# Two head groups, alternating column halves, two more weight slots and later maxima in a two-block transformer kernel on eight cores

## The chip, the cores and the metric

The kernel runs on one Trainium2 chip, as one program on its 8 NeuronCores. Each core has a tensor engine (PE; its weight loads are listed as PEld), a vector engine (DVE), a scalar engine (ACT), GpSimd (POOL) and a sync engine (SP), which here issues most DMAs. The cores do not talk to each other. The metric is the device time of one execution in microseconds, that of the slowest core. Lower is better.

## The reference

The input is one sequence of 512 tokens with 1024 channels. Two blocks follow each other.

The first block is a hybrid layer: forgetting attention (8 heads), stick-breaking attention (4 heads) and a multi-scale pool, then an output projection and a residual.

The second block has two layers. Layer 0 mixes with a chunkwise mLSTM (4 heads of 256 value channels), layer 1 with attention over a window of 128 tokens. That attention has 16 query heads, 4 key and value heads and a learned sink for each head:

```python
    # swa_sink_attention: q, shared k and v with a partial rope, band of 128 keys
    sink = sinks.astype(jnp.float32).reshape(A_KV_HEADS, A_GROUP)[None, None, :, :, None]
    m = jnp.maximum(jnp.max(scores, axis=-1), sink)
    e = jnp.exp(scores - m[..., None])
    probs = e / (jnp.sum(e, axis=-1) + jnp.exp(sink - m))[..., None]
    out = jnp.einsum('bnkgqs,bnskd->bnqkgd', probs.astype(x.dtype), vb).reshape(B, S, D_MODEL)
    return out @ w_o + b_o
...
        x = layer_norm(DEEPNORM_ALPHA * x + mix, mix_ln_g[i], mix_ln_b[i])
        x = layer_norm(DEEPNORM_ALPHA * x + squared_relu_mlp(x, mlp_w_up[i], mlp_w_down[i]), mlp_ln_g[i], mlp_ln_b[i])
        x = x + jax.nn.sigmoid(x @ ple_w_gate[i] + ple_b_gate[i]) * (p[i] @ ple_w_proj[i])
```

The MLP is 4096 wide. All arithmetic is float32 in and out.

## The kernel before

Each core computes the last 64 tokens of its own prefix ("own"), padded to 512 slots, and what these tokens depend on. The first block and the mLSTM are computed over 512 slots, as far as they are needed. From the mLSTM's output projection (`out2`) on, only 192 tokens remain: the 64 own ones and the 128 before them ("back"), which layer 1 needs as keys and values. After the keys and values (`kv3`) only the 64 own tokens are left.

**Rounds.** From `out2` on every weight matrix is a round of blocks of 128 x 1024 floats: `out2` 8 blocks, four `up` rounds of 8, `down` 32, `proj` 2, `gate` 8, then `q3` 8, `kv3` 4, `out3` 8 and again `up`, `down`, `proj`, `gate`. `own_blocks` multiplies the own tokens by a block in plain f32: two matmuls, one for each half of the output columns. The 64 tokens of the first half take array columns (and PSUM partitions) 0 to 63, those of the second half columns 64 to 127. Each f32 matmul is two passes in the trace, so a block is four. `back_blocks` multiplies the back tokens by split weights (high and low part, made by ACT and DVE).

**Ring.** Weights come in pairs of blocks (1 MB) through a ring of slots. `ring()` gives each pair the slot that is free first: nine slots from the start, five more (`RING_LAST`) when `kv3` is done, `MIXED` when `out2` is done, two (`RING_MORE`) when `down0` is done. SP issues the pairs in order; at each it waits until the slot's last reader is done, so one late slot holds all later pairs.

**Residual.** `own_residual` adds alpha times the own tokens to the sums of `out2`, `down0`, `out3` and `down1` by eight matmuls of 128 columns with alpha times the identity. Tile k goes to array half k // 4: first four for half 0, then four for half 1.

**mLSTM decays.** While `qk2` (8 tiles) runs on PE, ACT and DVE work out the gates in rows of 4 partitions (`memory_gates`), which ends with the row maxima in three bf16 parts (`PARTS_B`). After the last tile of `qk2`, `memory_columns` turns rows to columns, and `spread_maxima(0)` and `(1)` spread the maxima of two heads over PSUM; they wait for `PARTS_B`. Then come the value products `v2a` (4 weight blocks, each with two of the eight k tiles, for four token tiles in banks 1, 2, 3, 0) with `spread_maxima(2)` and `(3)` behind block 1. ACT turns the spread maxima into decays. The last tile of `qk2` lies in bank 3; ACT reads it (line 2124) after the column copies.

**Window attention.** `window_attention` exists on PE, ACT and DVE. Head row i (two heads, one on each half u of the partitions) has r = i // 4 and c = i % 4; r picks the row half of the query and key tiles. PE computes scores head row by head row, two 64 x 64 tiles with a 128 x 128 mask matmul behind each; DVE takes the maxima of four head rows at once (`masked`), ACT their exponentials, DVE the shares (`shared`). PE turns the probabilities, ACT and DVE copy them back (`PT_BACK`, `PT_OWN`), PE weighs the values (lines 1575 and 1577), DVE copies the result (`MT`) and `out3` follows, with the bias and the residual multiplied in while PE waits for the shares. Order within a core is set by each engine's program and by semaphores alone.

Of the kernel before, what the change touches and what calls it, by code (L numbers as in the profile page):

```python
# [35 lines left out]
SCORE3_BANKS = (0, 1, 3, 4)  # L36
# [121 lines left out]
def constant_columns(core):  # L158
# [17 lines left out]
    for g in range(M_HEADS):  # L176
# [4 lines left out]
        "head_mean": (r // HD == c // HD) / HD,   # L181
# [7 lines left out]
        "swap": (r + OWN) % P == c, "alpha": ALPHA * np.eye(P), "freq": np.broadcast_to(freq, (P, half)),  # L189
# [13 lines left out]
FIRST_CONSTANTS = 3 * P  # L203

# [25 lines left out]
def build(nc, x, weights, gate_weights, wide_weights, constants, params, positions, ple_in, bias_rows, out):  # L230
    with ExitStack() as ctx:
# [19 lines left out]
        SQ = sb("SQ", [P, 2, T])  # L251
        MEAN = sb("MEAN", [P, T])
        MIX = sb("MIX", [P, 2, T])
# [76 lines left out]
        with ExitStack() as sub:  # L330
# [3 lines left out]
            PT_BACK, PT_OWN = sb("PT_BACK", [P, 2, 2, 4, OWN], F32, sub), sb("PT_OWN", [P, 2, 2, 4, OWN], F32, sub)  # L334
# [30 lines left out]
        g_in = sem("g_in")  # L365
# [12 lines left out]
        stats_done, sd_ready = sem("stats_done"), sem("sd_ready")  # L378
        rstd_cols, rstd_ready = sem("rstd_cols"), sem("rstd_ready")
# [269 lines left out]

        def scores3(i):  # L650

            return PS[:, SCORE3_BANKS[i // 2], i % 2 * SEEN:(i % 2 + 1) * SEEN]

# [8 lines left out]
        def _(sp):  # L662
            sp.dma_start(W_raw[:, 0, :], weights[0]).then_inc(w_in[0], 16)
            sp.dma_start(PARAM[:, 0:KD], params[:, 0:KD]).then_inc(g_in, 16)
# [16 lines left out]
            for pair, (slot, use, free_at, handed_over) in enumerate(RING_PLACES):  # L681
# [4 lines left out]
                if free_at and handed_over:  # L686
# [49 lines left out]
        def _(pe):  # L736
# [147 lines left out]
            def spread_rstd(n):  # L884
                pe.wait_ge(rstd_cols, n + 1)
                spread_columns(RSTD_AT, 6).then_inc(rstd_ready, 1)

            def raw_product():
# [40 lines left out]
                for i in range(1, ph.tiles):  # L929
# [4 lines left out]
                    for k in range(KD):  # L934
# [5 lines left out]
                        if i == 3 and k == 3:  # L940
                            spread_rstd(0)
                    done.then_inc(block_done, 1)
                    if i == 2:
                        pe.wait_ge(c_in, 32)
                        pe.wait_ge(sq_added, KD - 1)
                        norm_columns(SQSUM, 5).then_inc(stats_done, 1)
# [338 lines left out]
            def own_residual(r, x_t, first=False):  # L1285

                for k in range(KD):
# [254 lines left out]
            def window_attention():  # L1542
# [3 lines left out]
                for i in range(Q_HEADS // 2):  # L1546
                    r, c = divmod(i, 4)
                    rows = slice(r * HD, r * HD + HD)
                    if i // 2 == 2:
                        pe.wait_ge(*own_taken("kv3"))  # L1550
                        pe.wait_ge(*back_taken("kv3"))
                    for u in range(2):
                        mm = pe.matmul(PS[u * OWN:(u + 1) * OWN, SCORE3_BANKS[i // 2], i % 2 * SEEN:(i % 2 + 1) * SEEN],
                                       QT[rows, c, u * OWN:(u + 1) * OWN], KT[rows, u, :], start=i % 2 == 0, stop=False,
                                       skip_group_check=True)
                    mm = pe.matmul(PS[:, SCORE3_BANKS[i // 2], i % 2 * SEEN:(i % 2 + 1) * SEEN], IDENT_B[:], WINDOW_MASK_B[:],
                                   start=False, stop=True, skip_group_check=True)
                    if i % 4 == 3:
                        mm.then_inc(scored3, 1)
                bias_own("out3", 2, 0)  # L1560
                own_residual(ROUNDS["out3"], own_tokens)
                for r in range(2):
                    pe.wait_ge(shared3, r + 1)
                    for c in range(4):
                        pe.transpose(PS[:, 5 - r, c * P:c * P + P], S3[:, 4 * r + c, 0:P], const("ident"))
                    for c in range(4):
                        mm = pe.transpose(PS[0:OWN, 6 + r, c * P:c * P + P], S3[:, 4 * r + c, P:SEEN], const("ident"))
                    mm.then_inc(probs_turned, 1)
                for r in range(2):
                    pe.wait_ge(probs_own, 2 + r)  # L1570
                    if r:
                        pe.wait_ge(probs_back, 1)
                    for u in range(2):
                        out, v = PS[r * HD:r * HD + HD, u, 0:4 * OWN], slice((2 * u + r) * HD, (2 * u + r + 1) * HD)
                        pe.matmul(out, KV_BACK[:, v], PT_BACK[:, r, u].rearrange("p c q -> p (c q)"), start=True,
                                  stop=False, skip_group_check=True)
                        mm = pe.matmul(out, KV_OWN[0:OWN, v], PT_OWN[0:OWN, r, u].rearrange("p c q -> p (c q)"), start=False,
                                       stop=True, skip_group_check=True)
                        if r:
                            mm.then_inc(weighed3, 1)  # L1580
                own_blocks("out3", whole("out3"), lambda k: MT[:, k, :], lambda k: pe.wait_ge(mt_ready, k // 4 + 1), opened=True)
# [68 lines left out]
        def _(act):  # L1650
# [39 lines left out]
            def first_norm():  # L1690
# [3 lines left out]
                act.wait_ge(g_in, 16)  # L1694
                for k in range(KD):
                    if k % (KD // X_PARTS) == 0:
                        act.wait_ge(x_in[k // (KD // X_PARTS)], 16)
# [7 lines left out]
                act.wait_ge(stats_done, 1)  # L1705
                act.activation(SMALL[:, RSTD_AT:RSTD_AT + NT], PS[:, 5, 0:NT], ACT.Sqrt, bias=EPS_COL[:, 0:1]).then_inc(sd_ready, 1)
# [344 lines left out]
            def window_attention():  # L2051
# [8 lines left out]
                for r in range(2):  # L2060
                    act.wait_ge(maxed3, r + 1)
                    for i in range(4 * r, 4 * r + 4):
# [3 lines left out]
                    act.wait_ge(sinks_less, r + 1)  # L2066
                    act.activation(SOFT[:, 3, 4 * r:4 * r + 4], SOFT[:, 3, 4 * r:4 * r + 4], ACT.Exp).then_inc(sinks_in, 1)
                for r in range(2):
                    act.wait_ge(probs_turned, r + 1)
                    if r == 0:  # L2070
                        act.activation(PT_BACK[:, r].rearrange("p u c q -> p c u q"),
                                       PS[:, 5, :].rearrange("p (c u q) -> p c u q", c=4, u=2), ACT.Copy).then_inc(probs_own, 1)
                    act.activation(PT_OWN[0:OWN, r].rearrange("p u c q -> p c u q"),
                                   PS[0:OWN, 6 + r, :].rearrange("p (c u q) -> p c u q", c=4, u=2),
                                   ACT.Copy).then_inc(probs_own, 1)
# [115 lines left out]
        def _(dve):  # L2191
# [55 lines left out]
            def reciprocal_columns(n):  # L2247
                rstd = SMALL[:, RSTD_AT:RSTD_AT + NT]
                dve.wait_ge(sd_ready, n + 1)
# [724 lines left out]
```

## Time and profile before

| what | value |
|---|---|
| median of 3 runs | 766.72 us (765.6 to 767.17) |
| profiled execution, device time | 767.61 us |
| its span on the slowest core (core 5) | 765.3 us |
| spans of the 8 cores | 759.1 to 765.3 us |
| mean granted TensorE clock of a core | 0.977 to 0.986 |
| PE busy on core 5 | 741.8 us, 97% of the span |
| DVE, ACT, POOL busy | 47%, 40%, 31% |
| read from HBM | 128.91 MB, 169 GB/s over the span |

Times in the profile count from the span's start on core 5, in microseconds. "PEclk" is the granted share of the TensorE clock: 1.00 is 2.4 GHz, 0.50 is 1.2 GHz. A chain row gives start, length and the work that the end of the program hangs on at that time. The 2.3 us between the span and the device time lie around the program.

### The profile page before, as it was taken

Reading aid. Unit: us, or ns where it says so; the run is one execution under the profiler, and the core shown is the slowest. Engines: PE = TensorE matmul, PEld = TensorE weight load, DVE = VectorE, ACT = ScalarE, POOL = GpSimd, SP = SyncE. Lnnn points to the kernel's source line nnn. Section 1 sums busy time; section 2 is a strip of 40 time slices with the busy share of each in tenths; the row PEclk is TensorE's granted clock in tenths of the full one; section 3 lists DMA queues with packets and bytes.
Section 4 is the critical chain, followed back from the end, with each engine's and each line's share of the span. In section 5 each row is a group of like instructions: output and inputs, shape, how many; then the busy total and the mean of one; then the engine's idle time right before and its main releaser. Section 6 shows DMA issues by size and latency. Waiting matters only on the chain.

```text
span 765.3 us, 9624 instructions; the slowest of 8 cores (759.1 to 765.3 us)
## 1 busy us (share of the span) xinstructions
PE 741.8 (97%) x3800; PEld 514.4 (67%) x3800; DVE 361.2 (47%) x503; ACT 302.5 (40%) x565; POOL 237.7 (31%) x194
## 2 busy tenths in 40 slices
PE   6999999999999999979999999999999999989996
PEld 4888888766877887868898666666666464623332
DVE  3374877156468215910006687664556663320002
ACT  4113252266588005132212476664555672211101
POOL 3877557610334665966772000000000000000000
PEclk7999999999999999989999999999999999899999
DMA  8432232210011222332369666655666859599993
GB/s 233 180 131 84 84 108 85 102 39 2 29 56 62 83 90 76 110 111 83 104 221 332 197 232 231 202 213 215 220 221 220 259 191 316 175 343 322 344 347 135
DMA packets 24418, 129.84 MB, mean 170 GB/s; under 512 B 3971, under 2 KB 4659, under 8 KB 12979
## 3 DMA queue, kind: packets, MB, share of 16 engines
q1 hardware_dynamic: 23552, 127.00, 48.5%
q10 hardware_dynamic: 822, 2.23, 1.0%
q8 instruction: 30, 0.49, 0.3%
q14 instruction: 14, 0.11, 0.1%
HBM read 128.91 MB, written 0.26 MB: 169 GB/s over the span
## 4 chain that ended last, share of the span: by engine, by line
PE 89%; DVE 5%; ACT 4%; DMA 1%; issue 0%; SPq 0%; DVEq 0%
PE PS L1260 20%; PE PS L1245 15%; PE PS L811 5%; PE PS L813 5%; PE PS L812 5%; PE PS L851 3%; PE PS L853 3%; PE PS L852 3%; PE PS L939 2%; PE PS L1187 2%; DMA X<-in_x 1%; PE PS L937 1%; PE PS L938 1%; PE PS L989 1%; PE PS L974 1%; PE PS L1012 1%
## 5 line engine op out<-in xcount | busy, mean ns | idle before, releaser
L714 POOL TENSOR_TENSOR W_lo<-W_raw,W_hi 128x1024 fp32r<-128x1024 f32 x61 | 153.4, 2514 | 5.1
L811 PE MATMUL PS<-A_hi,W_hi 128*128 128x512 f32 (+1 forms) x256 | 92.5, 361 | 0.9 <-POOL W_lo L714 0.8
L812 PE MATMUL PS<-A_hi,W_lo 128*128 128x512 f32 (+1 forms) x256 | 92.0, 359 | 0.0
L813 PE MATMUL PS<-A_lo,W_hi 128*128 128x512 f32 (+1 forms) x256 | 92.0, 359 | 0.0
L711 POOL TENSOR_TENSOR HOLD<-HOLD 1x1 f32<-1x1 f32 x61 | 15.7, 257 | 160.1 <-PE PS L1060 63.5
L712 POOL TENSOR_SCALAR W_hi<-W_raw 128x1024 fp32r<-128x1024 f32 x61 | 63.7, 1045 | 0.0
L2564 DVE TENSOR_TENSOR WB_lo<-RING_OWN,WB_hi 128x1024 fp32r<-128x1024 f32 x42 | 50.8, 1223 | 17.3 <-ACT WB_hi L1933 15.1
L811 PEld LDWEIGHTS PS<-A_hi,W_hi 128*128 128x128 f32 x256 | 48.3, 189 | 9.9 <-issue 2.0
L813 PEld LDWEIGHTS PS<-A_lo,W_hi 128*128 128x128 f32 x256 | 48.3, 189 | 7.3
L812 PEld LDWEIGHTS PS<-A_hi,W_lo 128*128 128x128 f32 x256 | 48.4, 189 | 7.1
L1933 ACT ACTIVATE WB_hi<-RING_OWN 128x1024 fp32r<-128x1024 f32 x42 | 43.8, 1043 | 0.0
L2511 DVE SCALAR_TENSOR_TENSOR DEC<-PS,DEC 128x896 f32<-128x896 f32 x4 | 4.4, 1092 | 72.7 <-PE PS L1176 72.7
L851 PE MATMUL PS<-W_hi,A_hi 128*128 128x512 f32 x96 | 38.3, 399 | 0.0
L1260 PE MATMUL PS<-RING_OWN,XT 128*64 128x512 f32 x160 | 37.8, 611 | 0.5 <-issue 0.5
L852 PE MATMUL PS<-W_lo,A_hi 128*128 128x512 f32 x96 | 37.9, 395 | 0.0
L853 PE MATMUL PS<-W_hi,A_lo 128*128 128x512 f32 x96 | 37.8, 394 | 0.0
L2322 DVE RECIPROCAL PS<-MIX 128x512 f32<-128x512 f32 x8 | 26.9, 3356 | 17.4 <-ACT MIX L1721 17.4
L1670 ACT ACTIVATE HOLD_ACT<-HOLD_ACT 1x1 f32<-1x1 f32 x84 | 16.8, 200 | 45.6 <-PE PS L1245 45.5
L2564 DVE TENSOR_TENSOR WB_lo<-RING_LATE,WB_hi 128x1024 fp32r<-128x1024 f32 x24 | 28.8, 1222 | 12.1 <-ACT WB_hi L1933 10.8
L1245 PE MATMUL PS<-WB_hi,XB_hi 128*128 128x512 f32 x96 | 31.6, 410 | 0.6 <-DVE WB_lo L2564 0.6
L1245 PE MATMUL PS<-WB_lo,XB_hi 128*128 128x512 f32 x96 | 30.5, 400 | 0.0
L1245 PE MATMUL PS<-WB_hi,XB_lo 128*128 128x512 f32 x96 | 30.2, 397 | 0.0
(433 smaller groups left out, 1470.3 us busy)
## 6 DMA issues: line engine op xcount, KB each, us to landing
RING_OWN<-in_wide_weights SPq DMA_DIRECT2D x38, 1024.0 KB, 6.8
W_raw<-in_weights SPq DMA_DIRECT2D x61, 512.0 KB, 3.3
RING_LATE<-in_wide_weights SPq DMA_DIRECT2D x21, 1024.0 KB, 9.0
RING_LAST<-in_wide_weights SPq DMA_DIRECT2D x10, 1024.0 KB, 15.6
W_raw<-in_wide_weights SPq DMA_DIRECT2D x7, 1024.0 KB, 7.3
MIXED<-in_wide_weights SPq DMA_DIRECT2D x6, 1024.0 KB, 7.5
RING_MORE<-in_wide_weights SPq DMA_DIRECT2D x6, 1024.0 KB, 13.8
X<-in_x SPq DMA_DIRECT2D x4, 512.0 KB, 10.3
```

What stands on the lines that cost most here:

```text
L712: pool.tensor_scalar(W_hi[:, s, :], W_raw[:, r, :], 1.0, 1.0, ALU.mult, ALU.mult).then_inc(w_hi, 1)
L714: pool.tensor_tensor(W_lo[:, s, :], W_raw[:, r, :], W_hi[:, s, :].bitcast(F32), ALU.subtract).then_inc(w_lo, 1)
L811: pe.matmul(PS[:, bank, at], W_hi[:, slot, w], hi[:, kk, at], start=first, stop=False)
L812: pe.matmul(PS[:, bank, at], W_lo[:, slot, w], hi[:, kk, at], start=False, stop=False)
L813: done = pe.matmul(PS[:, bank, at], W_hi[:, slot, w], lo[:, kk, at], start=False, stop=last)
L851: pe.matmul(out, A_hi[:, k, tokens], W_hi[:, slot, w], start=k == 0, stop=False)
L852: pe.matmul(out, A_hi[:, k, tokens], W_lo[:, slot, w], start=False, stop=False)
L853: return pe.matmul(out, A_lo[:, k, tokens], W_hi[:, slot, w], start=False, stop=k == KD - 1)
L1245: done = pe.matmul(PS[:, bank, :], tokens, w[:, at], start=first and n == 0, stop=last and n == 2, skip_group_check=True)
L1260: done = pe.matmul(PS[h * OWN:(h + 1) * OWN, r.banks[2], :], own(k), w[:, h * T:(h + 1) * T], start=first, stop=last, skip_group_check=True)
L1933: act.activation(WB_hi[:, slot, :], raw, ACT.Copy).then_inc(wide_hi, 1)
L2564: dve.tensor_tensor(WB_lo[:, i % W_SLOTS, :], wide_raw(n), WB_hi[:, i % W_SLOTS, :].bitcast(F32), ALU.subtract).then_inc(wide_split, 1)
```

## The change

1. **Maxima.** `spread_maxima(0)` and `(1)` move from the end of `qk2` to behind block 0 of `v2a`, `(2)` and `(3)` from behind block 1 to behind block 2.
2. **Residual.** `own_residual` takes its tiles in the order 0, 4, 1, 5, 2, 6, 3, 7, in all four places.
3. **Attention.** The head rows are taken in two groups g by j instead of by r: group g holds rows 4r + 2g + j. PE first issues the scores of a group, for each j the four 64 x 64 tiles of r and u, then its four masks. Scores with different r go to different PSUM banks. The probabilities are turned by group; ACT copies both `PT_BACK` halves and DVE both `PT_OWN` halves. The value products alternate between the two array halves, with 128 columns each in place of 256. `MT` is filled by group, and `out3` waits for the second group from its third block on.
4. **Ring.** Two more slots: the second half of `X` (free after the first back block of `out2`) and four fifths of a new tile `ROOM`, which now holds `MIX`, `MEAN` and `SQ` (free when the gated embedding is added to the back tokens, `embedded` 3). For that, the bias rows move from `X` into constants that are no longer needed.
5. **Semaphores.** `g_in` is merged into `x_in[0]`, and four of the first norm into `rstd_step`, with the same order of steps.

```diff
-                if i == 7:
-                    spread_maxima(0)
-                    spread_maxima(1)
             def later_decays(b):
-                if b == 1:
-                    spread_maxima(2)
-                    spread_maxima(3)
+                if b in (0, 2):
+                    spread_maxima(b)
+                    spread_maxima(b + 1)
...
             def own_residual(r, x_t, first=False):
-                for k in range(KD):
+                for k in (0, 4, 1, 5, 2, 6, 3, 7):
...
+    free_at += [ROUNDS["out2"].first + 1, ROUNDS["kv3"].last - 1]
+        RING += [X[:, 4:8, :].rearrange("p k t -> p (k t)"), ROOM[:, 0:4, :].rearrange("p k t -> p (k t)")]
-        BIAS = X[0:BIAS_ROWS[-1] + 1, 4:8, :].rearrange("p k t -> p (k t)")
+        BIAS = CONST[0:BIAS_ROWS[-1] + 1, STAGE_CONSTANTS:STAGE_CONSTANTS + 2 * D]
-                if free_at and handed_over:
+                if slot == len(RING) - 1 and handed_over:
+                    sp.wait_ge(embedded, 3)
+                elif free_at and handed_over:
...
-SCORE3_BANKS = (0, 1, 3, 4)
+SCORE3_BANKS = ((0, 1), (3, 4))
+TURNED3_BANKS = ((5, 6), (0, 7))
-                for i in range(Q_HEADS // 2):
-                    r, c = divmod(i, 4)
...
+                    for j in range(2):
+                        for r in range(2):
+                            rows, scores = slice(r * HD, r * HD + HD), scores3(4 * r + 2 * g + j)
+                            for u in range(2):
+                                part = slice(u * OWN, (u + 1) * OWN)
+                                pe.matmul(scores[part, :], QT[rows, 2 * g + j, part], KT[rows, u, :], start=j == 0, stop=False,
+                                          skip_group_check=True)
+                    for i in head_pairs(g):
+                        mm = pe.matmul(scores3(i), IDENT_B[:], WINDOW_MASK_B[:], start=False, stop=True, skip_group_check=True)
+                    mm.then_inc(scored3, 1)
...
+                for g in range(2):
+                    pe.wait_ge(probs_back, g + 1)
+                    pe.wait_ge(probs_own, g + 1)
                     for u in range(2):
+                        for values, probs, first in ((KV_BACK, PT_BACK, True), (KV_OWN[0:OWN], PT_OWN[0:OWN], False)):
+                            for r in range(2):
+                                v = slice((2 * u + r) * HD, (2 * u + r + 1) * HD)
+                                mm = pe.matmul(weighed3_sums(g)[r * HD:r * HD + HD, u, :], values[:, v],
+                                               probs[:, g, r, :, u, :], start=first, stop=not first, skip_group_check=True)
+                    mm.then_inc(weighed3, 1)
```

## Rows read from the trace of the kernel before

**Rows 1.** The page: shares of the chain that ended last, by engine

```profile
PE 89%; DVE 5%; ACT 4%; DMA 1%; issue 0%; SPq 0%; DVEq 0%
```

**Rows 2.** Chain of waits, end of qk2 and value blocks: start, length, work

```profile
326.50 2.57 DVE PARTS_B L2504
...
343.05 0.23 PE PS L1162 x2
343.73 0.28 PE PS L851
...
345.86 0.23 PE PS L851
```

**Rows 3.** Timeline, PE and ACT, end of qk2: start, length, instruction

```profile
324.62 0.66 PE L1148 MATMUL PS<-CONST,ROWS 4*128 4x4 f32 x8
...
327.02 0.60 ACT L2124 ACTIVATE MQK<-PS 128x512 f32<-128x512 f32 x1
```

**Rows 4.** Windows: busy time of PE, PEld, DVE, ACT, POOL; PEclk, DMA share, GB/s

```profile
661.30:668.10 6.80, 6.80 (x31) 3.52 (x28) 3.87 (x10) 3.58 (x18) 0.00 (x0) 0.50 1.00 324
...
681.90:685.00 3.10, 0.63 (x5) 0.54 (x5) 1.89 (x4) 0.29 (x1) 0.00 (x0) 1.00 1.00 307
685.20:688.60 3.40, 2.92 (x10) 1.21 (x10) 2.11 (x8) 0.00 (x0) 0.00 (x0) 0.50 0.98 405
```

**Rows 5.** Chain of waits: forgetting attention's weighing, and the residual in down1

```profile
163.98 1.02 PE PS L974 x16
...
718.25 1.03 PE PS L1290 x13
...
719.61 0.86 PE PS L1260 x3
```

**Rows 6.** Chain of waits: forgetting attention's scores (first row), then window attention

```profile
155.96 1.06 PE PS L989 x4
...
657.12 0.54 PE PS L1553 x4
...
658.32 0.19 PE PS L1556
...
663.22 1.90 PE PS L1304 x4
...
667.93 0.69 PE PS L1565 x4
...
670.22 0.65 PE PS L1575 x2
...
674.88 7.04 PE PS L1260 x32
```

**Rows 7.** Timeline, DVE and ACT, window attention

```profile
659.87 0.96 DVE L2734 TENSOR_REDUCE SOFT<-PS 128x4 f32<-128x768 f32 x1 [4.90 <-PE PS L1556]
...
661.26 0.42 ACT L2063 ACTIVATE S<-PS,SOFT 128x192 f32<-128x192 f32 x1 [3.85 <-DVE SOFT L2739]
...
662.86 0.21 ACT L2067 ACTIVATE SOFT<-SOFT 128x4 f32<-128x4 f32 x1
...
664.60 0.15 DVE L2747 TENSOR_TENSOR SOFT<-SOFT 128x4 f32<-128x4 f32 x1
...
665.00 0.96 DVE L2751 TENSOR_TENSOR S<-S,SOFT 128x768 f32<-128x768 f32 x1
```

**Rows 8.** Ring: SP's last issues, their landing, two windows, the chain's last rounds

```profile
722.96 3.76 SPq L693 DMA_DIRECT2D RING_OWN<-in_wide_weights  x3
...
DMA to landing us min/median/max: 26.4/27.1/27.9
...
651.10:657.00 5.90, 5.89 (x41) 4.80 (x40) 1.48 (x7) 0.87 (x2) 0.00 (x0) 1.00 0.01 4
...
700.00:720.00 20.00, 20.00 (x108) 7.63 (x104) 2.08 (x3) 2.99 (x5) 0.00 (x0) 1.00 1.00 342
...
751.83 7.04 PE PS L1260 x32
```

More of the change, by code:

```diff
@@ L250, in build @@
         SQSUM = sb("SQSUM", [P, T])
[L251 to L253 removed]
+        ROOM = sb("ROOM", [P, 5, T])
+        MIX, MEAN, SQ = ROOM[:, 0:2, :], ROOM[:, 2, :], ROOM[:, 3:5, :]
         SMALL = sb("SMALL", [P, 64])
@@ L648, in own_parts, with head_pairs, weighed3_sums @@
             return [slice(0, T)] if l == 0 else [slice(0, T // 2), slice(T // 2, T)]
+        def head_pairs(g):
+            return [4 * r + 2 * g + j for r in range(2) for j in range(2)]
         def scores3(i):
-            return PS[:, SCORE3_BANKS[i // 2], i % 2 * SEEN:(i % 2 + 1) * SEEN]
+            bank = SCORE3_BANKS[i % 4 // 2][i // 4]
+            return PS[:, bank, i % 2 * SEEN:(i % 2 + 1) * SEEN]
+        def weighed3_sums(g):
+            return PS[:, 3 + 2 * g:5 + 2 * g, 0:P]
         def own_tile(k):
@@ L1568, in window_attention @@
                     mm.then_inc(probs_turned, 1)
[L1569 to L1572, printed above, removed]
+                for g in range(2):
+                    pe.wait_ge(probs_back, g + 1)
+                    pe.wait_ge(probs_own, g + 1)
                     for u in range(2):
[L1574 to L1580, printed above, removed]
@@ L1583, in _ @@
+                    mm.then_inc(weighed3, 1)
+                own_blocks("out3", whole("out3"), lambda k: MT[:, k, :], lambda k: pe.wait_ge(mt_ready, 1 if k < 2 else 2), opened=True)
             raw_product()
@@ L2059, in window_attention, with pairs @@
                 act.activation(KV_BACK[:, 0:2 * P], back_sums("kv3", 0)[:, 0:2 * P], ACT.Copy).then_inc(taken, 1)
-                for r in range(2):
-                    act.wait_ge(maxed3, r + 1)
-                    for i in range(4 * r, 4 * r + 4):
+                def pairs(row, g):
+                    return SOFT[:, row, :].rearrange("p (r g j) -> p g r j", r=2, g=2)[:, g]
+                for g in range(2):
+                    act.wait_ge(maxed3, g + 1)
+                    for i in head_pairs(g):
                         last = act.activation(S3[:, i, :], scores3(i), ACT.Exp, bias=SOFT[:, 1, i:i + 1],
@@ L2065, in window_attention @@
                     last.then_inc(exped3, 1)
[L2066 to L2075, printed above, removed]
+                    act.wait_ge(sinks_less, g + 1)
+                    act.activation(pairs(3, g), pairs(3, g), ACT.Exp).then_inc(sinks_in, 1)
+                for g in range(2):
+                    act.wait_ge(probs_turned, g + 1)
+                    act.activation(PT_BACK[:, g].rearrange("p r j u q -> p (r j u q)"), PS[:, TURNED3_BANKS[g][0], :],
+                                   ACT.Copy).then_inc(probs_back, 1)
             def fetch_small():
@@ L2717, in window_attention, with pairs @@
                 halves = Q_HEADS // 2
-                most, less, total, sink, share = (SOFT[:, i, :] for i in range(5))
-                sinks = PARAM[:, PARAM_AT["sinks"][0]:PARAM_AT["sinks"][0] + halves]
+                def pairs(row, g):
+                    return SOFT[:, row, :].rearrange("p (r g j) -> p g r j", r=2, g=2)[:, g]
+                sinks = PARAM[:, PARAM_AT["sinks"][0]:PARAM_AT["sinks"][0] + halves].rearrange("p (r g j) -> p g r j", r=2, g=2)
                 dve.wait_ge(*own_taken("kv3"))
@@ L2742, in shared @@
[L2742 to L2747 removed]
+                    dve.tensor_scalar(pairs(1, g), most, -1.0, None, ALU.mult).then_inc(maxed3, 1)
+                    dve.tensor_tensor(pairs(3, g), sinks[:, g], most, ALU.subtract).then_inc(sinks_less, 1)
+                def shared(g):
+                    dve.wait_ge(exped3, g + 1)
+                    dve.wait_ge(sinks_in, g + 1)
+                    own(dve.tensor_tensor(pairs(2, g), pairs(2, g), pairs(3, g), ALU.add))
@@ L2748, in shared @@
                     own.wait()
-                    own(dve.reciprocal(share[:, part], total[:, part]))
+                    own(dve.reciprocal(pairs(4, g), pairs(2, g)))
                     own.wait()
-                    dve.tensor_tensor(S3[:, part, :], S3[:, part, :], share[:, part].unsqueeze(2).broadcast_to([P, 4, SEEN]),
+                    probs = S3[:].rearrange("p (r g j) t -> p g r j t", r=2, g=2)[:, g]
+                    dve.tensor_tensor(probs, probs, pairs(4, g).unsqueeze(3).broadcast_to([P, 2, 2, SEEN]),
```

98 lines of the change are left out of this document (40 added, 58 removed).

## The prediction, made before the result was known

> **What bounds the kernel now.** I read the page's chain first: 89% of the chain that ended last is PE, 5% DVE, 4% ACT and 1% DMA [rows 1]. So the kernel ends when PE has done its list, and a change pays where it takes PE time out or takes away a wait of PE that the chain runs through. Then I read the chain in the three places that the diff touches. At the end of `qk2` the chain leaves PE for DVE's `PARTS_B` [rows 2]. In the window attention PE goes from 657.12 to 674.88 [rows 6], part of it at 1.2 GHz [rows 4]. In the second layer's tail PE runs without a gap while the DMA engines are full [rows 8]. Last I read ACT and DVE beside PE in the attention [rows 7], since they hand PE its work there.
>
> **Maxima behind the value blocks.** PE ends the column transposes at 325.28 [rows 3] and starts spreading when `PARTS_B` is written, at 329.07 [rows 2]: 3.8 us idle, and the clock is at the lower level when it starts again. Blocks 0 and 1 of `v2a` and the first two spreads are done at 343.05, and two more spreads take 0.68 us at 2.4 GHz, until 343.73 [rows 2].
>
> After the change PE goes on with block 0. Its 24 matmuls take 0.23 us each [rows 2], 5.5 us. What is late next is the last `qk2` tile: ACT reads bank 3 only by 327.62 [rows 3], and the third token tile needs that bank. The first two tiles, six matmuls, run from 325.28 to 326.7, then PE waits about 1.0 us, and 18 matmuls end at 331.8. `PARTS_B` has been there since 329.07, so the spreads (0.68) follow at once, and block 1 ends at 331.8 + 0.7 + 5.5 = 338.0 in place of 343.05. The spreads of heads 2 and 3 only change places with block 2. ACT makes their decays later, while PE is on block 3, and PE asks for them before `v2b`; the 5.5 us of block 3 cover them, and what they took beyond it would be a wait ahead of `v2b`. GpSimd's split of weights waits for PE's blocks and moves with them. Gain 5.05 us if the clock stays up. If a wait of 1.0 us lets it fall as the one of 3.8 us did, a stretch of 3.4 us at half speed (the shortest in the rows [rows 4]) costs up to 1.7, so 3.4 to 5.05. I take 5.05, since the wait is nearly four times shorter than the one that cost the clock.
>
> **Residual in alternating halves.** In `down1` the eight matmuls hold the chain from 718.25 to 719.61, 1.36 us [rows 5], as four of them run on one array half while the other is mostly idle. In the forgetting attention 16 passes of the same size (128 rows, 64 columns, 128 moving) that do alternate take 1.02 us with their entry [rows 5]. The block before already uses 64 array columns, so part of that entry falls away: the saving lies between 0.34 and 0.5, and I take 0.45. Three of the four places (`out2`, `down0`, `down1`) lie on PE's chain: 1.35 us. The fourth is beside the shares and counts there.
>
> **Window attention.** I time it anew from the same start, 657.12, at 2.4 GHz. A pass over 512 columns with both halves busy costs 7.04 / 32 = 0.22 us [rows 6]; a pass alone over n columns so costs 0.44 x n / 512.
>
> Scores of a group: two passes for each j over 192 columns, four tiles at a time, 4 x 0.165 = 0.66, plus 0.14 for the change of tile shape (below). Masks: 0.19 for the first [rows 6] and three more at about 0.08. Together 1.25 us. The trace has no four 64 x 64 tiles at once; it has two row halves at once (four passes over 512 columns in 1.06 us [rows 6], which would be 1.76 one after another) and two column halves in every own block. If the row halves did not overlap here, 0.66 us more. I take the overlap.
>
> From the first scores to the shares of group 0: maxima, exponentials and sinks from 659.87 to 663.07, 3.2 us, then sum, reciprocal and product from 664.60 to 665.96, 1.36 us [rows 7]. DVE's maxima of group 1 fit into ACT's 1.8 us. So the shares of group 0 are there at 657.12 + 1.25 + 0.05 + 4.56 = 663.0, and those of group 1 another 1.8 us (five exponentials) later, with the handovers at 664.9. Bias and residual, 4.7 us at 1.2 GHz before [rows 6], need under 2 us at full clock and end long before 663.0: they are hidden, and so is the residual's new order there.
>
> Transposes of group 1: 1.1 us (four in 0.69 with entry [rows 6], four more without), to 666.0. The copies of group 0 are done by 665.6 and those of group 1 by 666.9, while the first group is weighed.
>
> Weighing: before, eight runs from 670.22 to 674.88, 0.58 each [rows 6]. The columns of a run (two passes over 256 alone) account for 0.44; the other 0.14 come with each change between 128-row and 64-row tiles. The new order keeps eight such runs, each with both halves over 128 columns: 0.22 + 0.14 = 0.36, so 2.9 us, to 668.9. Bounds: 2.04, the alternating passes of rows 5 twice, and 4.66, no overlap. The Trainium skill's page TensorEngine Tiling (Array Packing), section Key Properties, says that a change of the tiling mode, not of the tile, drains the engine, which speaks against weaving 128-row and 64-row tiles; by that rule, the trace agrees with its 0.14 us a run. Without a drain the runs would take about 1.8 us and the sum below would be larger by 1.1.
>
> The copy of group 0 into `MT` lies beside the weighing of group 1, that of group 1 beside `out3`'s first two blocks (1.76 us). So `out3` starts at 668.9 in place of 674.88: 6.0 us.
>
> From this comes the clock. Before, PE was at 0.50 from 661.3 to 668.1 in the scores, and from 685.2 after having been busy only 0.63 of the 3.1 us before [rows 4]. In the new order PE waits some 1.5 us for the shares of group 0 and 0.8 for those of group 1, much like that second place. I expect one lower stretch of 3.4 us in the attention, on transposes and weighing. It costs 1.7 where PE sets the pace, less on the waits: I take 1.3. Bounds: none, and 2.5 for a stretch as long as the one of 6.8. So 4.7 us, from 2.8 (long stretch and no overlap of row halves) to 6.0.
>
> **Ring.** The last pairs are issued until 726.7 and land up to 27.9 us later, the last at about 754.3. PE reaches its first block at 751.83 + 6/8 x 7.04 = 757.1 [rows 8]. The margin is 2.8 us, less than the 5.2 us that attention and `down1` are to give, and transfers run at 342 GB/s with the engines full, 3.07 us for a pair [rows 8]. The two slots are therefore the cover of that gain. `X` puts the ring one pair ahead throughout. `ROOM` and the slot behind it can be filled after the embedding of the back tokens, before the last key and value products, when DMA lies idle for 5.9 us (share 0.01 [rows 8]): room for two pairs. So the tail starts about two pairs, 6.1 us, earlier: margin 2.8 + 6.1 - 5.2 = 3.7 us. DMA stays hidden.
>
> Moved bias rows, moved constants, merged semaphores: the same DMAs and steps in the same order, nothing added to a queue; they cost nothing, and if one did, it would show in the first norm, at the start.
>
> **Sum.** 5.05 + 1.35 + 4.7 = 11.1 us. The profiled execution, 2.3 us of it around the span of 765.3, is 767.6, so 756.5 for an execution like it. That one is 0.9 above the median of the runs shown, 766.72; against the median, 755.6.
>
> **Rivals.**
> A. No lower clock in the attention: 6.0 in place of 4.7, 12.4 us, 754.3. For it: the scores, in which the clock fell before, take half as long. Against it: the waits for the shares. Chance 0.14.
> B. Attention gives only its lower bound, 2.8 us (row halves in turn, long lower stretch): 9.2, 757.5. For it: no row shows four quarters at once. Chance 0.12.
> C. The clock falls in `v2a`'s block 0 and the maxima give 3.4: 9.45, 757.3. Chance 0.12.
> D. DMA becomes the bound: the slots put nothing ahead, since the transfers are at their rate anyway, and the tail gives only the margin of 2.8 us in place of 5.2: 8.7, 758.0. Against it: the idle 5.9 us. Chance 0.07.
> E. Not faster: the handover of `ROOM` holds SP. Every later pair queues behind that one wait, and the first of them are used in the `up` rounds after `out3`. If `embedded` 3 came so late that those pairs landed over 11 us after their use, the whole gain would be gone. Against it: the addition that gives it precedes the keys, and the scores themselves depend on it. Chance 0.04, half of it slower.
>
> The forecast keeps 0.51. A measurement of this kernel tells about 0.2% (1.5 us) from no change. Faster by more than that 0.95, within 0.03, slower 0.02. The range goes from A with the weighing at its lower bound (752.8) to two of B, C and D together (759.5): 752.8 to 759.5. Nearly all of it is one sign.
>
> **What would show it.** Right: PE waits about 1 us in `v2a`'s block 0 for ACT's bank 3, none for `PARTS_B`, and 1.00 in the clock there; `own_residual` in about 0.9 us; four L1553-like tiles starting together and a group of scores in 1.25 us; PE idle ahead of the first transposes; the last pair landing 3 us or more ahead of its use. Wrong: a lower stretch around the value blocks, weighing over 4 us, a wait of PE for a ring slot, or the attention's DVE steps slower on the new strides.

## The result, and the profile after

The changed kernel takes 758.47 us (median of four executions, 756.95 to 760.21), the kernel before 766.94 (four, 765.60 to 767.96): ratio 0.9891, 95% interval 0.9861 to 0.9922. It is 8.5 us faster. I forecast 755.6 and 11.1 us; the time lies inside the range, 2.9 us above the forecast.

The profiled execution took 759.65 us, 8.0 less than that of before. The view of the cores gives each core's span and mean granted clock:

```profile
core 0: 750.2 us, clock 0.994
core 1: 749.6 us, clock 0.988
core 2: 757.4 us, clock 0.980
core 3: 749.9 us, clock 0.987
core 4: 754.6 us, clock 0.984
core 5: 747.1 us, clock 0.993
core 6: 750.4 us, clock 0.990
core 7: 749.2 us, clock 0.995
```

Before, the spans ran from 759.1 to 765.3. The median span fell by 12.2 us (762.25 to 750.05), the slowest, which is the time, by 7.9. The eight cores run one program; the two latest have the lowest mean clock. In all four executions the slowest core had a clock of 0.980 to 0.985 and the fastest one of 0.986 to 0.995.

Where that comes from is seen by cutting each core's span where PE starts each part (worked out from the two traces; `out3` counts from the end of the weighing; us):

| stage of PE | before, core 5 (least to most of 8) | after, core 2 (least to most of 8) |
|---|---|---|
| start to column transposes | 324.62 (321.27 to 324.62) | 323.09 (320.35 to 323.45) |
| column transposes to `o2` | 51.68 (51.13 to 52.33) | 46.94 (46.89 to 46.94) |
| `o2` to `out2`'s residual | 44.73 (44.52 to 46.18) | 45.05 (44.52 to 46.22) |
| `out2`'s residual to `kv3` | 217.91 (216.27 to 217.92) | 217.81 (215.31 to 217.85) |
| key and value products | 18.17 (16.65 to 18.18) | 18.16 (16.66 to 18.17) |
| scores to `out3` | 17.76 (15.82 to 19.02) | 14.76 (11.82 to 14.76) |
| `out3` to the last transposes | 85.07 (85.07 to 85.41) | 86.46 (84.58 to 86.46) |
| rest | 5.37 (4.92 to 5.37) | 5.08 (4.87 to 6.37) |

The stage of the maxima is shorter on every core, by 4.2 to 5.4 us. The least length of every later stage with an edit in it is shorter too, but core 2 has nearly the greatest length in each. Its stage to `kv3`, which holds two of the residual's places, is only 0.1 us shorter than core 5's before, though the least fell by 1.0; run 10 shows why.

The page's chain, against [rows 1], is still PE's, at nearly the same share:

```profile
PE 87%; ACT 4%; DVE 3%; DMA 3%; POOL 2%; issue 1%; ACTq 0%; SPq 0%; DVEq 0%; POOLq 0%
```

End of `qk2`, core 2, in the chain of waits (start, length, work; against [rows 2, 3]):

```profile
323.16 0.60 PE PS L1160 x8
...
325.49 0.61 ACT MQK L2130
326.14 0.50 PE PS L863
...
330.55 0.23 PE PS L1174 x2
...
342.21 0.23 PE PS L1174 x2
```

PE goes from the column transposes (L1160) into block 0, waits 0.8 us for ACT's `MQK`, and spreads the maxima (L1174) behind blocks 0 and 2. No core has a stretch at 1.2 GHz there.

The window attention on core 5, which stayed at 2.4 GHz there (chain of waits, against [rows 6, 7]):

```profile
645.51 0.88 PE PS L1567 x16
646.39 0.45 PE PS L1570 x4
...
653.30 0.66 PE PS L1578 x4
653.96 0.44 PE PS L1580 x4
654.39 2.94 PE PS L1589 x32
657.33 4.87 PE PS L1272 x21
```

and the same work on core 2:

```profile
658.86 1.12 PE PS L1578 x4
659.98 0.85 PE PS L1580 x4
660.83 4.98 PE PS L1589 x32
665.82 2.75 PE PS L1272 x5
```

Core 2's windows (columns as in [rows 4]) show why the transposes (L1578, L1580) and the weighing (L1589) take 1.7 to 1.9 times as long:

```profile
651.10:658.60 7.50, 5.64 (x68) 3.43 (x68) 5.02 (x14) 4.09 (x20) 0.00 (x0) 1.00 0.76 261
658.70:668.90 10.20, 10.04 (x48) 4.76 (x50) 2.23 (x5) 2.26 (x4) 0.00 (x0) 0.50 0.93 323
669.00:679.00 10.00, 7.03 (x36) 2.71 (x34) 2.72 (x8) 0.29 (x1) 0.00 (x0) 1.00 0.81 295
679.10:682.50 3.40, 3.40 (x12) 1.18 (x10) 1.17 (x5) 0.00 (x0) 0.00 (x0) 0.51 0.92 333
```

The stretch at 1.2 GHz begins at 658.7, at the end of PE's second wait for the shares, and lasts 10.2 us, into `out3`'s blocks. The waits of PE on core 2 (in total, times, longest) are these:

```profile
PE PS L1353 <- DVE LN L2587: 2.3, 3, 0.8
PE PS L1578 <- DVE S L2759: 2.1, 2, 1.5
PE PS L1334 <- DVE SQSUM L2597: 1.7, 1, 1.7
PE PS L1524 <- DVE XB_lo L2576: 1.5, 1, 1.5
```

On core 5, whose clock held in the attention, the last three are the same, so the length of a wait does not tell the two cores apart. The first has one wait less:

```profile
PE PS L1353 <- DVE LN L2587: 1.6, 2, 0.8
```

The residual in `down1` (L1302, core 2's chain) takes 0.87 us against 1.36 [rows 5]:

```profile
711.07 0.87 PE PS L1302 x16
```

The ring, core 2: the last issue on SP (count, duration, start), its landing, and the rounds that use it (against [rows 8]):

```profile
L705 SPq DMA_DIRECT2D MIXED<-in_wide_weights x1: 328/328/328, 715.3 to 715.3; - x1
...
DMA to landing us min/median/max: 24.6/24.6/24.6
```

```profile
744.16 7.04 PE PS L1272 x32
```

The pair lands at 739.9 and is used at 744.16 + 6/8 x 7.04 = 749.4, 9.5 us later; on core 5 the lead is 6.2, and over the eight cores it is about 5 to 10.

For the experiments: pairs of cores ran at a granted 0.81 for 2 to 190 us at a time in many executions there, so I compare stage lengths on PE, and times only of executions with little of it ("undisturbed" below).

### The profile page after: what moved, and what is told of

It reads as the page before. It is cut to its first block, busy times and chain, and to the rows that moved or that the text cites. A ratio compares the mean times of both kernels' runs of the same rounds, so it can differ in the third digit from the quotient of the medians.

```text
span 757.4 us, 9655 instructions; the slowest of 8 cores (747.1 to 757.4 us)
## 1 busy us (share of the span) xinstructions
PE 735.2 (97%) x3816; PEld 509.7 (67%) x3816; DVE 362.5 (48%) x504; ACT 302.1 (40%) x564; POOL 237.7 (31%) x194
## 4 chain that ended last, share of the span: by engine, by line
PE 87%; ACT 4%; DVE 3%; DMA 3%; POOL 2%; issue 1%; ACTq 0%; SPq 0%; DVEq 0%; POOLq 0%
PE PS L1272 20%; PE PS L1257 14%; PE PS L823 6%; PE PS L824 5%; PE PS L825 5%; PE PS L863 3%; PE PS L865 3%; PE PS L864 3%; PE PS L951 2%; PE PS L1199 2%; PE PS L949 1%; PE PS L950 1%; PE PS L1001 1%; DMA X<-in_x 1%; PE PS L986 1%; POOL W_lo L726 1%
## 5 line engine op out<-in xcount | busy, mean ns | idle before, releaser
L823 PEld LDWEIGHTS PS<-A_hi,W_hi 128*128 128x128 f32 x256 | 48.3, 189 | 10.3 <-issue 2.3
L2328 DVE RECIPROCAL PS<-ROOM 128x512 f32<-128x512 f32 x8 | 26.9, 3356 | 17.5 <-ACT ROOM L1728 17.5
L2570 DVE TENSOR_TENSOR WB_lo<-RING_LATE,WB_hi 128x1024 fp32r<-128x1024 f32 x22 | 26.2, 1223 | 10.2 <-ACT WB_hi L1940 9.4
L1272 PE MATMUL PS<-RING_OWN,HT 128*64 128x512 f32 x112 | 25.5, 595 | 0.0
## 6 DMA issues: line engine op xcount, KB each, us to landing
RING_LAST<-in_wide_weights SPq DMA_DIRECT2D x10, 1024.0 KB, 17.1
```

The source lines that it names most:

```text
L823: pe.matmul(PS[:, bank, at], W_hi[:, slot, w], hi[:, kk, at], start=first, stop=False)
L1272: done = pe.matmul(PS[h * OWN:(h + 1) * OWN, r.banks[2], :], own(k), w[:, h * T:(h + 1) * T], start=first, stop=last, skip_group_check=True)
L2570: dve.tensor_tensor(WB_lo[:, i % W_SLOTS, :], wide_raw(n), WB_hi[:, i % W_SLOTS, :].bitcast(F32), ALU.subtract).then_inc(wide_split, 1)
```

## The experiments

My theory of the shortfall: the structure gives what I forecast and more, but PE's remaining waits put stretches at 1.2 GHz behind them on some cores, and the slowest core carries the most of these. The rival: such stretches come without regard to the waits, or the attention's saving was lost elsewhere.

**1. The maxima alone, on the kernel before.**

```
-                if i == 7:
-                    spread_maxima(0)
-                    spread_maxima(1)
...
-                if b == 1:
-                    spread_maxima(2)
-                    spread_maxima(3)
+                if b in (0, 2):
+                    spread_maxima(b)
+                    spread_maxima(b + 1)
```

> The kernel before with one edit: the spreads of the maxima go behind value blocks 0 and 2. My theory: this part is worth what the stage from the last column transposes to the o2 product shows in the two traces, 51.85 us before and 46.91 after (medians over the cores), so 4.9 us on every core: about 762.0 us against 766.9, PE's wait for PARTS_B gone, 0.8 us for ACT's bank 3 in its place, no lower clock there. Rival: the stage is shorter but the clock falls in a later stage in return, or the slowest core is set by other stages: a gain under 3 us, 764 or more.

Measured: the stage takes 46.89 to 46.94 us on all eight cores, as in the changed kernel. The next stage, to `out2`'s residual, is 44.52 on five cores as before, so nothing is paid back there. No execution was undisturbed, so the times (783.1 against 785.4) say nothing; the amount rests on the stage, 4.9 us, and the 762.0 us that I expected stay untested.

**2. The changed kernel without the two new slots.**

```
-    free_at += [ROUNDS["out2"].first + 1, ROUNDS["kv3"].last - 1]
...
-        RING += [X[:, 4:8, :].rearrange("p k t -> p (k t)"), ROOM[:, 0:4, :].rearrange("p k t -> p (k t)")]
```

> The changed kernel without the two new ring slots (X's second half and ROOM). My theory: the slots are the cover of the gain in attention. The last pair landed 2.9 us ahead of its use before on the slowest core and 0.5 us on cores 0 and 1; attention and residual now bring its use some 6.5 us closer, so PE waits 3 to 6 us in the second layer's tail on cores at full clock, and the time is 760 to 763 us. Rival: the DMA engines would have been early enough without them (the transfers also start earlier by what PE gains): 758.5 us, no wait of PE for a slot.

Measured: no wait of PE for a slot on any core; the last pair lands 1.0 to 1.7 us ahead of its use on cores 0, 3, 4 and 5. But all eight cores ran the stage to `kv3` partly at 0.81 (220.2 to 228.9 us against 215.3 to 217.9), and the times, 772.5 to 849.2 us, decide nothing. On cores 0 and 3 the tail was 1.3 to 1.5 us longer than the changed kernel's least (85.9 and 86.1 against 84.58), so as an estimate the lead at full clock would have been about nothing. My 3 to 6 us were not there: on core 0 attention and tail together took 97.7 us against 102.8 before, and the lead did not shrink, as SP's issues are released by PE's progress and moved forward with it. By this estimate the slots about break even here; run 10 shows when they count.

**3. Idle products in the waits for the shares.**

```
+            def fill(bank, count):
+                for _ in range(count):
+                    pe.matmul(PS[:, bank, 0:256], const("ident"), CONST[:, 0:256], start=True, stop=True,
+                              skip_group_check=True)
...
+                    fill(7 if g else 5, 1 if g else 3)
                     pe.wait_ge(shared3, g + 1)
```

> The changed kernel with idle products of PE in its two waits for the shares: three of 128x128 by 256 columns ahead of the first wait, one ahead of the second, into banks that nobody reads, some 0.44 us each by the 0.109 us of a 128-column transpose, so 1.3 of the 1.5 us and 0.44 of the 0.6 us are filled. They compute nothing that is used. Theory 1, the clock falls after PE's waits: the lower stretches in the attention (10.2 us on cores 2 and 6, 3.4 on cores 3 and 4) are gone, scores to out3 take 11.8 us on all eight cores, and the slowest core gains up to 2.9 us: 755.5 to 757 us. Theory 2, the lower stretches come from something else than these waits: they stay, 758.5 us, or a little more if the idle products delay the transposes.

Measured: scores to `out3` take 11.82 to 11.85 us on all eight cores, though PE does more. Theory 1 holds for this place. Part of the lower clock only moved on: behind `out3`'s norm six cores had 6.8 us at 1.2 GHz, in the two profiles of the changed kernel (the one above and run 5) one of 16. The times, 772.1 to 780.4 us, were all disturbed, so the 755.5 to 757 us that I expected stay untested.

**4. The same in the other waits of the stretch.**

```
                 free_back(r)
+                fill(7, 3)
                 tokens = back_tokens("emb0")
...
+            fill(1, 1)
             pair_stats(2)
+            fill(1, 3)
             turn_own_norm(2)
...
+            fill(1, 1)
             pair_stats(3)
```

> As the kernel with idle products in the waits for the shares, and the same in PE's other waits of the stretch: three ahead of the wait for the back tokens of the key and value products (1.5 us), one and three in the two waits of the norm behind out3 (0.8 and 1.7 us), one in the last norm's (0.8 us). Theory 1: the lower stretches that sat there too (636 to 645, in the attention, 667 to 682 us; each 1.5 to 1.9 us of time on the slowest core) are gone, the cores come closer together, and the time is near what the cores with hardly any lower clock show now, 747 to 750 us of span: 750 to 753 us. Theory 2: the same number of lower stretches at the same places, 758 us.

Measured: key and value products 16.66 to 16.70 us on all cores (18.2 on most before), attention 11.82 to 11.85, no stretch at 1.2 GHz from 626 to 740 us on any core. The ratio to before is 0.982, but with an interval of 0.968 to 0.996: from `out2`'s residual to `kv3` these cores took 5 to 11 us more than the changed kernel's least, at the granted 0.81. What the idle products alone are worth in time stays open; runs 7 to 9 hold them beside other edits.

**5. The changed kernel again.**

> The changed kernel itself, unedited, on the chip on which the others of this set run, as their measure. By the traces so far: scores to out3 between 11.8 us (no lower clock) and 14.8 us (10.2 us at 1.2 GHz) from core to core, key and value products 16.7 or 18.2 us, out3 to the last residual from 43.2 us up.

Measured: attention 11.82 to 14.76, median 13.4: two cores with none of the lower clock in it, two at 12.4, four above 14.3. Spans 746.3 to 757.5. Undisturbed executions: 759.3 and 759.8 us.

**6. The old attention in the changed kernel.** The hunks of the attention are taken back, those of the other parts kept.

```
-SCORE3_BANKS = ((0, 1), (3, 4))
-TURNED3_BANKS = ((5, 6), (0, 7))
+SCORE3_BANKS = (0, 1, 3, 4)
...
```

> The changed kernel with the attention of before (eight half-array score steps, two head groups by rows, the old transposes and weighing); maxima, residual order and ring as changed. My theory: scores to out3 take 17.8 us again on most cores, 19.0 with a 10.2-us stretch at 1.2 GHz, 15.8 with none, so the attention's 6 us are lost and nothing else moves: the time is 3 to 6 us above the changed kernel's on this chip, by how long the changed kernel's lower stretch is on the slowest core. Rival: part of the gain of the attention was paid back elsewhere, so that taking it out costs under 2 us.

Measured: the stage takes 16.4 to 17.3 us, median 17.1 (the residual's new order stays in it; I had expected 17.8), so the new attention is worth 3.7 us on the median core, and 5.2 from this kernel's 17.03 to the 11.82 of the cores in run 5 whose clock held. But the time differs by only 2.0 us (two undisturbed executions each: 761.3 and 761.8 against 759.3 and 759.8), below my 3 to 6 and at the rival's bound: the new attention's stretch at 1.2 GHz runs on into `out3`, so that on the slowest core of run 5 attention and tail together take 101.3 us, against at most 102.2 here on the cores with an undisturbed tail.

**7. Waits filled, weighing grouped by tile shape.**

```
-                    for u in range(2):
-                        for values, probs, first in ((KV_BACK, PT_BACK, True), ...):
+                    for values, probs, first in ((KV_BACK, PT_BACK, True), ...):
+                        for u in range(2):
```

> The changed kernel with idle products of PE (not used by anything) in its waits for the back tokens of the key and value products, for the shares and in the norms behind, and the weighing of a group reordered: both 128-row runs, then both 64-row runs, four changes of tile shape fewer. By my term (0.14 us for a change of rows) scores to out3 take 11.83 - 0.56 = 11.3 us; by the Trainium skill's rule (TensorEngine Tiling (Array Packing), Key Properties), a change of mode drains the engine, the same direction. Rival: the 0.14 us come with every new weight tile, not with the change of shape, and the stage stays at 11.8 us. Time as the kernel with idle products alone, within 0.6 us.

Measured: 11.23 to 11.24 us on all eight, 0.59 less; core 0's chain has the 32 passes in 2.34 us, not 2.94:

```profile
654.96 2.34 PE PS L1597 x32
```

Four changes of shape fewer save 0.6 us, 0.15 each, so the 0.14 belongs to the change. The Trainium skill (TensorEngine Tiling (Array Packing), Key Properties) says that a change of the tiling mode, not of the tile alone, drains TensorE. This trace agrees, with its 0.15 us a change. The tail is 83.2 on all cores. Five of six executions take 750.2 to 752.4 us.

**8. Waits filled, bias products with 65 rows.**

```
+                return CONST[0:BIAS_ROWS[-1] + 1, BIAS_ROWS[row]:BIAS_ROWS[row] + 1].broadcast_to([BIAS_ROWS[-1] + 1, width])
...
-                    pe.matmul(PS[:, r.banks[h], :], const("one", P, rows), BIAS[rows, at + h * T:at + (h + 1) * T],
+                    pe.matmul(PS[:, r.banks[h], :], one_row(row, P), BIAS[:, at + h * T:at + (h + 1) * T],
```

> The changed kernel with idle products in the same waits, and the bias products of gate0, q3, out3 and gate1 with 65 rows of the bias tile and a stationary that picks the one row (a column of the unit matrix, repeated) in place of one row; the sums are the same. In the kernel with idle products alone one lower stretch of 3.4 us at 1.2 GHz is left between the start of down0's end and the key and value products, at 614 to 624 us on seven cores, right behind the one-row products of gate0's bias (1.98 us). Theory: PE's one-row products count as a wait; with 65 rows the stretch is gone on most cores and the time falls by up to 1.7 us. Rival: it comes from PE's waits of 0.5 us for split weights 20 us ahead: the stretch stays and the time with it.

Measured: no stretch at 1.2 GHz from 19 to 741 us on any core. `out2`'s residual to `kv3` takes 214.5 to 215.4 us, against 215.3 to 217.9 in run 7, where four cores had the stretch. Three executions take 749.0 to 751.1. The theory holds. The least is 0.8 shorter too, which I had not expected: on core 2 of both profiles, without a stretch in either, 0.3 of it lies at `gate0`'s bias for the own tokens, 0.4 from its bias for the back tokens to the next transposes, and the rest at `q3`'s bias.

**9. All three together.**

> The changed kernel with all three additions that helped: idle products in PE's waits from the key and value products on (they compute nothing that is used), the weighing of a group by tile shape, and bias products of 65 rows in place of one. If the three are independent, every core shows 16.7 us for the key and value products, 11.24 from the scores to out3, 41.84 from out3 to the last residual, at most 215.4 from the first residual to the key and value products, no stretch at 1.2 GHz between 600 and 740 us, and the time is 748.5 to 750 us, 0.5 us under the kernel with the whole-row bias. Rival: PE now reaches the end of the ring, and the 0.6 us of the weighing are waited for there.

Measured: every stage as expected to 0.1 us (to `kv3` 215.5 us at most), and five of six executions of 748.8 to 750.3 us; ratio to before 0.9773, interval 0.9752 to 0.9794. It beats both kernels; the changed kernel's ratio was 0.9891. Core 4, its slowest, from 600 to 740 us:

```profile
600.00:740.00 140.00, 137.65 (x748) 65.87 (x746) 40.32 (x87) 37.02 (x80) 0.00 (x0) 1.00 0.89 304
```

and the same window of the changed kernel's slowest, core 2, with the clock at 0.93:

```profile
600.00:740.00 140.00, 131.98 (x672) 62.25 (x668) 37.01 (x76) 34.29 (x76) 0.00 (x0) 0.93 0.87 302
```

**10. That kernel without the two slots** (edit as in run 2).

> The same kernel without the two new ring slots. In the kernels with idle products the last pair lands 1.6 to 6.5 us ahead of its use; by my estimate the two slots put 6.1 us ahead, so without them PE waits 0 to 4 us in the last rounds on most cores: from the last residual to the last transposes 42 to 45 us in place of 41.24, and the time is 1 to 4 us longer. Rival: the transfers move forward with PE as they did in the changed kernel without the slots, which lost nothing there: no wait for a slot, the same time.

Measured: 753.1 to 754.1 us in six executions, ratio to before 0.9829, interval 0.9808 to 0.9850, so 4.6 us above run 9. The tail takes 86.6 to 89.9 us in place of 83.07. PE's waits on core 5 name the cause:

```profile
PE PS L1268 <- DMA RING_OWN<-in_wide_weights: 3.6, 3, 2.0
...
PE PS L1268 <- DMA RING_MORE<-in_wide_weights: 1.1, 1, 1.1
```

With slots the last pair lands 4.2 to 5.5 us ahead. So they bring it forward by that plus the 3.5 to 6.8 us that the tail is longer here, 8 to 12 us, not my 6.1; 4.6 us of this show in the time.

The slots have a price too, which I had at nothing. With them (run 9) the stage to `kv3` takes 214.4 to 214.5 us on four cores and 215.3 to 215.5 on the four that came late to `out2`'s residual (more than 44.52 us for the stage before). Without them it takes 214.5 to 214.6 on all eight, four late ones among them. In the changed kernel the late cores are 0, 2, 4 and 7, and the stage is 0.9 longer on them as well, beside the stretch at 1.2 GHz that 2 and 4 have in it. On core 2 there ACT's first two DMA issues behind `out2`'s tokens (`EMBED_IN`) take 2.1 us, on core 5 0.9; ACT's and DVE's split of the weights comes later, and PE waits once more, 0.7 us, for the norm (L1353). Which of the two slots does it is not shown.

**11. The kernel before, with idle products in its 3.8 us wait.**

```
                 if i == 7:
+                    for _ in range(8):
+                        pe.matmul(PS[:, 7, 0:256], const("ident"), CONST[:, 0:256], start=True, stop=True,
+                                  skip_group_check=True)
                     spread_maxima(0)
```

> The kernel before with eight idle products (0.44 us each, not used by anything) ahead of PE's wait of 3.8 us for PARTS_B, the wait itself unchanged. If that wait costs the clock, the 3.4 to 6.8 us at 1.2 GHz behind it are gone and the stretch from the column transposes to o2 is 51.85 less what of the measured 4.94 is not the shorter wait (3.8 to 0.8, 3.0 us): 1.9, so 49.9 us on every core. Rival: the clock falls there for another reason, and the stretch stays at 51 to 52 us.

Measured: 49.55 to 49.59 us on all eight cores against 51.1 to 52.3, and the clock stays up (core 5):

```profile
326.00:336.00 10.00, 9.79 (x49) 7.92 (x48) 1.74 (x1) 3.40 (x11) 6.79 (x7) 1.00 0.33 107
```

So 2.3 us of the maxima's 4.9 were the clock that the wait had cost.

**12. The old order of the residual in the changed kernel.**

```
-                for k in (0, 4, 1, 5, 2, 6, 3, 7):
+                for k in range(KD):
```

> The changed kernel with the residual's eight products in the old order (one column half, then the other). My theory: 0.45 to 0.5 us back at each of out2, down0 and down1, about 1.4 us of PE's time; by stages 0.95 more from out2's residual to the key and value products (216.3 at least, in place of 215.3) and 0.45 more from down1's residual on (41.85 in place of 41.38); nothing in the attention. Rival: the old order costs nothing where PE has other work behind it.

Measured, by the least of each stage: 216.32 against 215.31 to `kv3`, so 0.5 each at `out2` and `down0`, and 85.06 against 84.58 from `out3` on. One thing was not expected: the attention takes 11.83 us on all eight cores, with no lower clock. The old order is 0.5 us longer just ahead of the wait for the shares, so that the longest of those waits is 1.0 us, not 1.5 (core 5; the same on all eight):

```profile
PE PS L1578 <- DVE S L2759: 1.6, 2, 1.0
```

In the two profiles of the changed kernel some lower clock fell into the attention on ten of 16 cores. That the new order costs the clock there is thus suggested by one profile; it agrees with run 3. As in run 3, it came back at the next waits: five cores had 6.8 us at 1.2 GHz behind `out3`'s norm, so that attention and tail together take 96.9 to 98.5 us on the six undisturbed cores (median 98.2), against 96.4 to 101.3 in the two profiles (median 97.9).

## Why the prediction was right and where it was wrong

- **Maxima**: forecast 5.05 us, measured 4.94 in the medians (4.74 between the two slowest cores). PE waited 0.8 us for ACT's bank where I had 1.0, and 0.8 us did not cost the clock. Rival C is out. Run 11 splits the gain: 2.3 us clock, the rest the shorter wait.
- **Residual**: 0.49 us each where I took 0.45. I called the fourth place hidden. It is, but shortening it lengthened a wait, which the sum had at nothing. On the slowest core two of the three places show almost no gain (217.81 against 217.91 us to `kv3`), as the new slots cost 0.9 us there (run 10): another term that I had at nothing.
- **Attention at full clock**: 17.76 to 11.82 us, 5.9 against my 6.0; 1.9 of it is the clock of before, as its core 6, whose clock held, took 15.82. The parts agree: scores and masks 1.33 us to their end, second shares 7.79 us after the first score (forecast 7.78), weighing 2.94 (2.9). The row halves overlap: 16 quarter passes in 0.88 us. B's first half is out.
- **Clock in the attention**: this term failed. "I expect one lower stretch of 3.4 us in the attention ... I take 1.3", with a bound of 2.5. Cores 3 and 4 show just that (13.3 us, a cost of 1.5). But core 2, which sets the time, has one stretch of 10.2 us, and so has core 0, which sets it in run 5. On core 2 it costs 14.76 - 11.82 = 2.9 us in the attention, above my bound. From `out3` on, core 2 takes 86.46 us against 84.58 on core 5, another 1.9, most of it the same stretch's end in `out3`'s blocks, which I had counted as untouched. The term was 1.3 and is 4.8 on the slowest core. These 3.5 us and the slots' 0.9 are more than the 3.2 us by which the profile's 7.9 us fall short of 11.1. The forecast was saved from this by luck: the changed kernel's slowest core reached the column transposes 1.5 us earlier than the slowest core before, while that stage differs by more from core to core of one kernel (320.35 to 323.45 us, in run 5 320.99 to 325.56).
- **What the sum stood on**: I worked the gain out on one core and took it for all. The median span fell by 12.2 us, more than I forecast, but the time is the slowest of eight, and the spread of the spans grew from 6.2 to 10.3 us. Before, six cores had 6.8 us at 1.2 GHz in the attention; now four have none there, two 3.4 and two 10.2.
- **Ring**: DMA stayed hidden, as forecast, with a lead of about 5 to 10 us rather than 3.7. That the slots "are therefore the cover of that gain" is not borne out for this kernel (run 2, by estimate) and is right for the kernel of run 9, which is 9 us faster (run 10). D and E did not occur: PE waits for no slot.
- **Range**: its lower end does not follow from its terms. A with the weighing at 2.04 us gives 753.4, not 752.8; the result lies inside either way.

The number, 758.5 us, lies nearest to D's 758.0 and B's 757.5. Of their mechanisms only the second half of B's, the long lower stretch, came about.

## What to carry to other kernels

Price a wait of the engine that sets the end not by its length but with the stretch at half clock that may follow it, and take the worst core's stretch when the time is the slowest core's; a saved half microsecond ahead of a wait can be a longer wait. Where one such stretch is taken away, look for it behind the next wait. Waits that can't be removed can be filled with products that nobody reads: here this cost nothing and, with the weighing grouped and fuller bias products, took the ratio to before from 0.9891 to 0.9773. A cover (here the ring's slots) is tested only when the engine it feeds is fast enough to need it, and it can cost time elsewhere.

## What the runs showed of the hardware

With the same program and the same waits in the attention, the stretch at 1.2 GHz in the attention was absent, 3.4 or 10.2 us long from core to core (runs of the changed kernel: 16 cores in two profiles). The clock also falls without a wait of PE just ahead: on core 2 of the changed kernel the chain has no gap, but one-row products (L1324), ahead of the stretch from 610.9 to 614.3:

```profile
605.56 2.77 PE PS L1257 x12
608.33 1.91 PE PS L1324 x4
610.24 5.92 PE PS L1257 x18
```

Such a stretch, beginning in the passes right behind these products, came on 39 of 88 cores in the eleven profiles with one-row products, and on none of 24 with 65 rows (runs 8 to 10), where the 18 passes behind them take 4.11 us, not 5.92 (run 9, core 5):

```profile
605.29 1.72 PE PS L1328 x4
607.01 4.11 PE PS L1257 x18
```

There is a lower granted clock of another kind, 0.81, which here came with PE busy; run 11's core 5, busy 59.5 of 60 us:

```profile
680.00:740.00 60.00, 59.52 (x244) 20.54 (x244) 4.87 (x12) 4.86 (x9) 0.00 (x0) 0.81 1.00 336
```

It came and went on two cores at once: in run 12's profile cores 2 and 3 had it from 681 us to 762 and 765, and their spans are 765.9 and 766.4 us, while the other two cores of that die took 749.2 and 753.9.
